# Denominator matmuls of two attention steps issued together, with eight buffers of exponentials, in an encoder layer on eight cores

## What was changed

The values' products stay in every step. The denominators' matmuls are left out of the even steps, and each odd step issues those of the step before it and its own, eight instead of four. The number of matmuls is as before. PT has eight buffers instead of four, and ScalarE's wait for a free one follows the new order. TensorE's wait for VectorE's copy of bank 6 moves to the first odd step of a sum.

```diff
-                PT = [sb(p2, "PT%d" % i, [128, 1024], BF16) for i in range(4)]
+                PT = [sb(p2, "PT%d" % i, [128, 1024], BF16) for i in range(8)]
...
                         for g in (2 * T, 2 * T + 1):
                             kt = g % 32
                             for e in range(2):
-                                pe.matmul(ps[4 + o % 2][64 * e:64 * e + 64, :], Vaug[:, kt, e, :], PT[g % 4][:, e * 512:(e + 1) * 512], start=(kt == 0), stop=(kt == 31))
-                        if T % 16 == 0 and o >= 1:
+                                pe.matmul(ps[4 + o % 2][64 * e:64 * e + 64, :], Vaug[:, kt, e, :], PT[g % 8][:, e * 512:(e + 1) * 512], start=(kt == 0), stop=(kt == 31))
+                        if T % 16 == 1 and o >= 1:
                             pe.wait_ge(dve_dsb, o)
-                        for r in range(4):
-                            e, g = r // 2, 2 * T + r % 2
-                            mm = pe.matmul(ps[6][32 * r:32 * r + 32, :], ones_b[:], PT[g % 4][:, e * 512:(e + 1) * 512], start=(T % 16 == 0), stop=(T % 16 == 15))
-                        mm.then_inc(pe_PV, 1)
+                        if T % 2 == 0:
+                            return
+                        for Tq in (T - 1, T):
+                            for r in range(4):
+                                e, g = r // 2, 2 * Tq + r % 2
+                                mm = pe.matmul(ps[6][32 * r:32 * r + 32, :], ones_b[:], PT[g % 8][:, e * 512:(e + 1) * 512], start=(Tq % 16 == 0), stop=(Tq % 16 == 15))
+                        mm.then_inc(pe_PV, 2)
...
-                                if T >= 2:
-                                    act.wait_ge(pe_PV, T - 1)
-                                act.activation(out=PT[g % 4][:], in_=psall[:, sl * 1024:(sl + 1) * 1024], func=AF.Exp, scale=0.125).then_inc(act_exp, 1)
+                                if T >= 4:
+                                    act.wait_ge(pe_PV, T // 2 * 2 - 2)
+                                act.activation(out=PT[g % 8][:], in_=psall[:, sl * 1024:(sl + 1) * 1024], func=AF.Exp, scale=0.125).then_inc(act_exp, 1)
```

## The program it belongs to

```python
h = modulate(rms_norm(x, norm_mix_g), sh1, sc1)
q_a, k_a, v_a, qk_m, v_m, o_m, gates = jnp.split(h @ w_in, splits, axis=-1)
# attention: 4096 tokens, 8 heads of 64 over 2 key/value heads, no mask
s = jnp.einsum('bkgqd,bksd->bkgqs', q_blk, kt).astype(jnp.float32) * scale
p = jax.nn.softmax(s, axis=-1).astype(vt.dtype)
y_attn = jnp.einsum('bkgqs,bksd->bkgqd', p, vt)
# beside it: a bidirectional mLSTM of 4 heads of 128
y_mem = bidirectional_mlstm(qk_m, v_m, o_m, gates, conv_w, conv_b, gate_b, mlstm_norm_g)
x = x + g1 * (jnp.concatenate([y_attn, y_mem], axis=-1) @ w_out)
h = modulate(rms_norm(x, norm_ffn_g), sh2, sc2)
x = x + g2 * ((jax.nn.silu(h @ w_gate) * (h @ w_up)) @ w_down)
return rms_norm(x, final_norm_g)
```

## Baseline

| what | value |
| --- | --- |
| median of 3 runs | 2832.01 us |
| lowest, highest | 2827.05 us, 3071.94 us |
| profiled execution, its own time | 2833.85 us |
| profiled execution, span of the slowest core | 2832.3 us |
| spans of the 8 cores | 2806.5 to 2832.3 us |
| PE busy | 2472.3 us, 87% |
| ACT busy | 1500.5 us, 53% |
| DVE busy | 1021.9 us, 36% |
| POOL busy | 433.4 us, 15% |
| exponentials (L998), 1024 of them | 976.6 us busy, 44.1 us idle ahead of them |

### Profiler output for the unedited kernel

How to read it: one execution, slowest core, us unless ns; L and a number is a source line. 1 busy time by engine, 2 the same in 40 slices (tenths; PEclk the granted TensorE clock), 3 DMA queues, 4 the chain that set the end, 5 groups by cost and what they waited for, 6 DMA issues and landing times.

```text
span 2832.3 us, 45529 instructions; the slowest of 8 cores (2806.5 to 2832.3 us)
## 1 busy us (share of the span) xinstructions
PE 2472.3 (87%) x14894; PEld 1032.3 (36%) x14894; DVE 1021.9 (36%) x1925; ACT 1500.5 (53%) x2106; POOL 433.4 (15%) x626
## 2 busy tenths in 40 slices
PE   3798989888999898888888828989898989898988
PEld 2344444322333333223232203444444444443443
DVE  2555555211144444334333203333232324242422
ACT  1244443599999999989999912222222222131311
POOL 1222222101232332222222210000000000000000
PEclk9899999999999999999999969999999999999999
DMA  8523231312454443432320056334333343434341
GB/s 167 123 71 75 77 95 38 105 37 60 76 100 76 82 82 69 49 82 53 65 62 24 26 106 168 134 108 131 112 127 117 122 121 118 125 121 121 117 124 47
DMA packets 153620, 262.95 MB, mean 93 GB/s; under 512 B 32496, under 2 KB 66672, under 8 KB 152176
## 3 DMA queue, kind: packets, MB, share of 16 engines
q1 hardware_dynamic: 135440, 205.36, 25.2%
q0 software_dynamic: 17952, 54.67, 10.6%
HBM read 251.27 MB, written 58.11 MB: 109 GB/s over the span
## 4 chain that ended last, share of the span: by engine, by line
PE 71%; ACT 13%; issue 7%; DVE 4%; DMA 3%; ACTq 0%; SPq 0%; POOLq 0%; DVEq 0%; POOL 0%
PE psall L1243 11%; PE psall L1249 11%; PE psall L1263 11%; ACT s_PT L998 11%; PE psall L882 7%; PE psall L895 6%; PE psall L359 5%; PE psall L1219 3%; PE psall L900 3%; PE psall L377 3%; PE psall L390 2%; PE psall L366 1%; DMA s_win<-w_in 1%; DMA s_fngb<-fngb 1%; PE psall L395 1%
## 5 line engine op out<-in xcount | busy, mean ns | idle before, releaser
L998 ACT ACTIVATE s_PT<-psall 128x1024 bf16<-128x1024 f32 x1024 | 976.6, 1031 | 44.1 <-PE psall L882 32.5
L882 PE MATMUL psall<-s_q_t,s_KT 64*128 64x512 bf16 x2048 | 401.8, 384 | 111.9 <-ACT s_PT L998 105.9
L1243 PE MATMUL psall<-s_h2T,s_wgt 128*128 128x512 bf16 x1408 | 346.1, 390 | 55.4 <-DVE s_h2T L1332 51.5
L1296 ACT ACTIVATE s_sg<-psall 128x512 f32<-128x512 f32 x176 | 105.1, 597 | 478.0 <-PE psall L1243 477.9
L1249 PE MATMUL psall<-s_h2T,s_wut 128*128 128x512 bf16 x1408 | 340.9, 386 | 0.0
L895 PE MATMUL psall<-s_PT,s_Vaug 128*64 128x512 bf16 x2048 | 319.8, 392 | 0.7 <-ACT s_PT L998 0.7
L1263 PE MATMUL psall<-s_wdT,s_hid 128*128 128x512 bf16 x1408 | 308.6, 379 | 0.9 <-DVE s_hid L1344 0.9
L1344 DVE TENSOR_TENSOR s_hid<-s_sg,psall 128x512 bf16<-128x512 f32 x176 | 121.0, 687 | 518.9 <-PE psall L1249 518.9
L882 PEld LDWEIGHTS psall<-s_q_t,s_KT 64*128 64x128 bf16 x2048 | 113.8, 92 | 321.9 <-issue 299.2
L1243 PEld LDWEIGHTS psall<-s_h2T,s_wgt 128*128 128x128 bf16 x1408 | 139.7, 100 | 228.6 <-issue 70.0
L900 PE MATMUL psall<-s_PT,s_ones_b 128*32 128x512 bf16 x2048 | 205.8, 391 | 7.5 <-issue 7.5
(11 more groups left out here) (164 smaller groups left out, 2625.7 us busy)
## 6 DMA issues: line engine op xcount, KB each, us to landing
s_wgt<-wg_s SPq DMA_DIRECT2D x176, 256.0 KB, 2.7
s_wut<-wu_s SPq DMA_DIRECT2D x176, 256.0 KB, 2.7
s_xt<-x SPq DMA_DIRECT2D x64, 512.0 KB, 8.0
out<-s_ot POOLq DMA_DIRECT2D x32, 512.0 KB, 2.9
qk_s<-s_qk_st SPq DMA_DIRECT2D x64, 128.0 KB, 1.8
s_wa<-w_ada POOLq DMA_DIRECT2D x32, 256.0 KB, 5.5
s_rb<-rec_s SPq DMA_DIRECT2D x64, 128.0 KB
s_QK<-qk_s SPq DMA_DIRECT2D x32, 256.0 KB, 6.6
```

The costliest lines, as they stand in the source:

```text
L882: mm = pe.matmul(ps[2 * sl + e][:, :], KT[hp:hp + 64, kt * 128:(kt + 1) * 128], q_t[qb % 2][hp:hp + 64, pr, :], start=True, stop=True)
L998: act.activation(out=PT[g % 4][:], in_=psall[:, sl * 1024:(sl + 1) * 1024], func=AF.Exp, scale=0.125).then_inc(act_exp, 1)
L1243: mm = pe.matmul(bg[:, :], wgt[n % 4][:, k * 128:(k + 1) * 128], h2T[:, k, :], start=(k == 0), stop=(k == 7))
L1296: act.activation(out=sg[n % 2][:], in_=ps[2 * (j % 2)][:, :], func=AF.Silu).then_inc(act_sg, 1)
```

## Timing with the edit

Slower: a run takes 1.3% more time than it did.

| what | before | after |
| --- | --- | --- |
| median | 2830.55 us | 2865.63 us |
| ratio, 95% interval | | 1.0126 [1.0103, 1.0149] |
| profiled execution, span | 2832.3 us | 2863.8 us |
| middle stage, first exponential's start to last one's end, median of the 8 cores | 1076.4 us | 1109.6 us |

What follows compares the result with a forecast made beforehand. It took ScalarE's exponentials as the limit, with TensorE bound closely to them by two score slots. Losses of 40 and 13 us less a 19 us gain made 34 us, taken as 30: 2862 us, between 2834 and 2890.

Steps and rivals of the forecast that it cites:

- odd steps without a copy: In 192 odd steps without a copy waiting for the second mLSTM piece, exponentials start up to 0.21 us later: 40 us lost.
- odd steps with one: In the 64 odd steps where ScalarE copies the second mLSTM piece, the copy starts later: 13 us lost.
- even steps with one: In 64 even steps ScalarE's copy waits 0.30 us each for the second mLSTM piece; ending that gains 19 us.
- ScalarE sets the pace: Where the change acts, six exponentials run back to back in 5.79 us, one every 0.95 us, while TensorE has idle slots.
- hardly any slack ahead of its second scores: Behind the denominators, scores at 1004.01 allow an exponential at 1004.56; the fifth of six starts at about 1004.53.
- the added four cost 0.21 us: In odd steps, the added denominators' matmuls put about 0.21 us more ahead of the second scores.
- the way to 2915 us: Second four ones-matmuls cost a full 0.40 us: 256 odd steps lose 102 us, less 19; slower than 2% had chance 0.11.
- the switch saved in two steps: On TensorE, one switch from values to ones saved in two steps, estimated at 0.13 us, on an engine that isn't the limit.
- TensorE's later wait for VectorE's copy of the denominators (bank 6): The later wait for bank 6 is worth little, as ScalarE shows no gap there; no size in us was given.
- ScalarE can't use what even steps gain, except where its copy waits: Even steps shed 0.34 us; only the 64 whose copy waits for the second mLSTM piece benefit, 19 us in all.

## Afterwards

### Why the direction and the total were right, and two terms were not

The change cost 1.26% (2830.55 to 2865.63 us). The main cause is the place of the extra matmuls in the odd steps. Eight denominators' matmuls there take 0.215 us more from their start to the next scores than four did (0.548 against 0.333 us, medians), and they stand ahead of the step's second scores and of the mLSTM piece behind them, for both of which ScalarE waits. (Every step ends with a first, second or third piece of the mLSTM's work. Behind a second piece ScalarE makes a copy of what came out. The times of steps below are distances from the start of one exponential to the start of the next.) With the even steps' matmuls left out of the sum altogether, so that only four were in each odd step, the kernel took 0.9977 of the time before; with the eight moved behind the piece in only 64 of the 256 odd steps, 1.0041 in place of 1.0122.

The prediction was 2862 us by a sum of +40 us (odd steps without a copy), +13 us (odd steps with one) and -19 us (even steps with one). The total held partly by luck, since two errors cancelled. It had 53 us of cost for the added matmuls and 19 us of gain from the even steps. By the kernel with only four in the odd steps, the added four cost 41 us in the traces, and taking the others out of the even steps brought 0.23% (0.10 to 0.36%), 6.5 us; that makes 35 us. The steps one by one:

- That ScalarE sets the pace and TensorE has hardly any slack ahead of its second scores: right, and tighter than said. The second scores were not just in time but already late in steps with a first mLSTM piece: one exponential followed the other by 1.12 us there, and by 0.90 to 0.92 us where nothing waited.
- That the added four cost 0.21 us: right, 0.215 us. Had they cost 0.40 us each time, the way to 2915 us would have been open.
- That the switch saved in two steps is 0.13 us and has no taker: right in size, 0.12 us (twice 0.333 us, less 0.548 us).
- That TensorE's later wait for VectorE's copy of the denominators (bank 6) is worth little: right, TensorE sat idle for 0.0 us ahead of the denominators' matmuls.
- Odd steps without a copy, 40 us predicted: 34.3 us measured, spread otherwise than thought. First steps paid the 0.21 us in full. Steps with a third piece whose step before had a copy mostly paid nothing (median 0.90 us before and after), because the copy gives TensorE time; among the first 32 items, where there is no copy, odd third steps went from 1.04 to 1.32 us.
- "ScalarE can't use what even steps gain, except where its copy waits": this step failed as a reading of the even steps. Those without a copy gained 19.2 us, 13.9 us of it in the 64 first ones, whose distance fell from 1.12 to 0.90 us. But with only four matmuls in the odd steps these took 16.9 us longer than before, so most of the gain was handed on as a longer wait, and little of it was a gain of the whole. The prediction read six exponentials in 5.79 us as unbroken work at one per 0.95 us; the stretch held 0.17 us of waiting too short for a mark. The Trainium skill, page "ScalarE: Activation LUTs", section "What ACT_TABLE_LOAD costs", has back-to-back activations overlap by about 93 ns; with the 1.02 to 1.04 us of one here that is an estimate of 0.93 to 0.95 us between starts, which would have seemed to confirm the wrong reading. The trace does not agree and decides: 0.90 to 0.92 us, an overlap of some 0.12 us.
- Even steps with a copy, 19 us of gain predicted: 5.0 us measured. The 0.34 us taken out ahead of the second scores can hardly be used, since these scores need the slot that the exponential two groups before them is reading. Before, they started 0.26 us after that exponential's end; now 0.14 us after it, which was the least that this handover took (0.144 us in the median). The piece then starts 0.51 us behind them instead of 0.42 us, and the copy's wait went only from 0.25 to 0.22 us (medians).
- Odd steps with a copy, 13 us predicted: 23.7 us measured, and 21.7 us came back when the matmuls were moved behind the piece. The term was mis-sized because it counted only the piece's 0.21 us. The even first step ahead of it no longer delays the exponential, so ScalarE is also ready some 0.2 us sooner and waits for it: 0.22 us of waiting became 0.55 us. With only the four matmuls of before in the odd steps, and so no later piece, the distance was still 1.69 us where it had been 1.51 us, so 0.18 us of it is this part: 11.4 us over the 64 steps, out of the 13.9 us that the even first steps gained. The other 12.3 us are the added matmuls, which is the 13 us of the prediction.

An even second step of the changed kernel shows the slot as the limit. TensorE is ready early and waits (0.17 us) for ScalarE before the second scores, and ScalarE still waits for the piece:

```profile
1003.53 0.39 PE L882 MATMUL psall<-s_q_t,s_KT 64*128 64x512 bf16 x2
...
1003.86 0.62 PE L895 MATMUL psall<-s_PT,s_Vaug 128*64 128x512 bf16 x4
...
1004.65 0.39 PE L882 MATMUL psall<-s_q_t,s_KT 64*128 64x512 bf16 x2 [0.17 <-ACT s_PT L1001]
...
1005.16 0.22 PE L940 MATMUL psall<-s_Vo,s_Sm 128*128 128x129 bf16 x1
...
1005.64 0.37 ACT L1009 COPY s_Hraw<-psall 128x258 f32<-128x258 f32 x1 [0.21 <-PE psall L945]
```

What is behind both errors: with two score slots the scores of a group can't start before ScalarE has read the group two before it (0.14 us after its end at the least), so TensorE can't save up what an even step frees for the next odd one, while time added in an odd step is mostly paid at once. This is worked out from the waits in the kernel's code and the rows; no run gave it a third slot. What stays open is why the piece starts later behind its scores in even steps (0.51 against 0.42 us); it also waits for VectorE and GpSimd (0.47 us for VectorE in one such step of the kernel with the matmuls moved), and no run took that wait away.

### What to carry to other kernels

When two engines alternate over two buffers, batching small work can cost more than it saves if the batch stands in one long piece ahead of what the other engine waits for. Look for a place behind the last thing that is awaited in the step, and count the slack of each kind of step by itself. Here the better place won back 0.8 of the 1.2%, in the one kind of step where it was tried; that the batch can be made faster than the kernel before was not shown. Work out the distance from start to start of the pacing instruction in its cleanest stretch first: if a stretch without marked waits is longer than that, it holds waits. And what is freed in one step can be handed on as a longer wait in the next, so add up a whole period and not single steps.

### What the runs showed of the hardware that was not expected

- Four matmuls with 32 columns of weights and 512 of data, on four column groups of the array, took 0.333 us from their start to the next scores, and eight took 0.548 us. So the second four cost 0.215 us, and the rest, 0.12 us, is an estimate of the switch to the scores. The Trainium skill, page "TensorE: Matmul & The Clock Gate", section "Back-to-back issue gap", gives about 216 ns as the isolated gap from one matmul of 512 columns to the next at the full clock, and about 131 ns for each in a sustained stream. The trace agrees with the first figure, 0.215 us for a whole set of four side by side at a granted clock of 0.99; no run here shows the second.
- Exponentials of 128x1024 from PSUM last 1.02 to 1.04 us and start 0.90 to 0.92 us apart where nothing waits, an overlap of about 0.12 us.
- From the end of an exponential to the start of the scores that take its slot it is 0.14 us at the least in the medians, and from the start of such scores to the start of their exponential, where that one waits, 0.54 us (1002.94 to 1003.48).
